# Decays of the scan's first two head pairs inside the second-to-last projection unit, the residual scaled on GpSimd, the router product turned round

## The chip, the cores and the metric

One of the eight cores of a Trainium2 chip runs the whole program. The metric is the device time of one execution in microseconds (us). Engines: PE is TensorE, DVE is VectorE, ACT is ScalarE, POOL is GpSimd, SP is SyncE, which here only issues weight DMAs.

## The reference, cut to what matters

Four layers over 256 tokens of width 1024; each is a mixer, a layer norm, a mixture-of-experts block (MoE) and a layer norm. Layers 0 and 3 have the scan mixer (SSD), layer 1 sliding-window attention (SWA), layer 2 chunk attention (CA).

```python
for i in range(DEPTH):                       # DEPTH = 4, kind = i % 3
    mix = (ssd_mixer, swa_mixer, chunk_attn_mixer)[i % 3](x, ...)
    x = layer_norm(ALPHA * x + mix, ...)
    x = layer_norm(ALPHA * x + moe_ffn(x, ...), ...)

# ssd_mixer
z, xbc, dt_raw = split(x @ w_in);  xs, bs, cs = silu(depthwise_conv(xbc))
decay = exp(where(causal, acs[l] - acs[s], -inf))          # 32 heads of 64 columns
y = einsum(cb, decay, xs * dt) + ...;  y = (y + d_skip * xs) * silu(z)
y = y * rsqrt(mean(y * y per group of 512 columns) + eps) * norm_w @ w_out
# chunk_attn_mixer: softmax(q k / 8 + rel_bias[:, clipped distance]) v
# moe_ffn
scores = sigmoid(t @ router_w)               # 16 experts in groups of four
# best group by its two highest scores, two experts of it, gates normalised
y = sum_e gates[:, e] * (silu(t @ w_gate[e]) * (t @ w_up[e])) @ w_down[e]
```

## The kernel before

Each engine has one hand-written instruction stream, and the streams meet in counting semaphores. Weights come through a ring of six 1 MB slots (`put`, issued by SP as a slot comes free); in a MoE the ring has twelve slots, six of them (`ring2`) over memory that the mixer uses as `arena`.

A projection goes by units of 256 weight columns, two tiles each. For every tile ACT writes the rounded high part (`tile_high`, L890), DVE the remainder (`tile_low`, L1220), and PE does 24 matmuls (`in_tile`, L422): high by high, low by high, high by low, for eight blocks of the contraction.

**The SSD mixer** has 20 units, numbered 0 to 19: twelve feed the convolution, the last eight give `silu(z)`. After units 15 to 18 PE turns the convolved x (L500) and DVE scales it (`scaled`). Then comes a loop over 16 column tiles c, of two heads each. For a head h, PE spreads its cumulative sums over a bank (`bc`, L482), ACT takes the exponential (`decay`, L965 and L966), DVE masks it (`products`, L1404), PE multiplies (`yh`, L515), DVE adds the skip (`gating`), POOL gates (`gated`, L1701), ACT and DVE split it into two parts (L897, L1225) and PE does the output product two tiles later (`out_part`, L539). `bc(0)` and `bc(1)` stand behind units 18 and 19, and in the loop `bc` is one pair of heads ahead. Every four tiles the four output banks are scaled and added to x by `group_sum` (L1428), which PE waits for before it starts the next group; `sumsq` (L526) is the mean square that the scaling needs. In tile 2 of the loop ACT multiplies x by ALPHA (L986). POOL writes the selectors of `bc` (`select`, L1692).

**Norms.** `norm` on DVE adds the residual by halves of 512 columns (L1249, L1252), takes statistics (L1262), POOL takes the root (L1725), and ACT and DVE write normalised rows. PE fills part of the time with matmuls of constants (L398), and turns x (L408).

**MoE.** PE multiplies the turned x by the router weights (L698), with x as the stationary operand and 16 columns moving, 32 matmuls. Then it multiplies x by ALPHA into the combine banks (L708), 16 matmuls for the second half of the tokens, and, once ACT's exponential (L1096) is there, 16 for the first. ACT writes the high part of x (L1094) ahead of the exponential, DVE the low part (L1546) ahead of the sigmoid (L1548) and the ranking that ends in `chosen` (L1561). Then come the positions (L712 to L716) and the one-hot matrices (L1580) with which x is gathered (L733).

**CA start.** The relative bias is loaded, reversed on DVE (L1464 to L1466), written to DRAM 64 times by POOL's queue (L1748), and read back as a skewed matrix (L1752) before the first logits. PE's fifth unit is the first of v (`v_half(8)`, L579), whose ring slot is refilled in this stage.

## Time and profile before

| | |
|---|---|
| median of 3 runs | 1317.3 us (1317.02 to 1317.35) |
| the profiled execution, its own time | 1318.21 us |
| its span, first to last instruction | 1316.1 us |
| PE, DVE, ACT, POOL busy | 92%, 47%, 40%, 8% |
| mean granted TensorE clock | 0.963 of full |
| DMA traffic | 298.12 MB, mean 227 GB/s |

The clock is that which the chip granted to TensorE: 1.00 is 2.4 GHz, 0.50 is 1.2 GHz. "Busy" leaves out semaphores and DMA issues. "Released by" tells which instruction ended the idle time before another. The profiled execution took 0.9 us more than the median; 2.1 us lie outside its span.

### The profile page before, as it was taken

How to read it: one execution, taken by the hardware profiler on the slowest of the kernel's cores; microseconds unless marked ns; L12 is line 12 of the kernel's file. 1: busy time of each engine (PE TensorE's matmuls, PEld its weight loads, DVE VectorE, ACT ScalarE, POOL GpSimd, SP SyncE). 2: the span in 40 equal slices, each digit the busy share in tenths (PEclk: the TensorE clock that was granted, in tenths of full speed). 3: DMA queues.
4: the chain of work that ended last, by engine and by line, in shares of the span. 5: the costliest groups of instructions: out<-in, count | busy, mean ns of one | idle time of the engine just before them, and what ended most of it. 6: DMA issues, size and time to landing. Idle time of an engine off the chain costs nothing.

```text
span 1316.1 us, 19271 instructions
## 1 busy us (share of the span) xinstructions
PE 1209.4 (92%) x7574; PEld 880.1 (67%) x7574; DVE 620.8 (47%) x1142; ACT 532.3 (40%) x1011; POOL 101.9 (8%) x195
## 2 busy tenths in 40 slices
PE   6999898899989889999879889999999989889995
PEld 6999776854448767444769767444799977675442
DVE  4895577511146653112625354112698667651114
ACT  3654554232235543222425344222555465433221
POOL 2000133000014000000000000000000023200000
PEclk8999899799999898999989998999999989979998
DMA  7444302869954156999464056999145420377990
GB/s 299 168 166 165 119 33 96 320 283 411 421 227 160 33 214 266 365 421 419 63 219 170 24 193 286 368 420 419 71 160 191 162 97 33 117 299 316 416 415 35
DMA packets 42397, 298.12 MB, mean 227 GB/s; under 512 B 4738, under 2 KB 4930, under 8 KB 7234
## 3 DMA queue, kind: packets, MB, share of 16 engines
q1 hardware_dynamic: 39744, 288.38, 55.4%
q0 software_dynamic: 2272, 8.06, 2.5%
q8 instruction: 61, 1.00, 0.3%
q10 hardware_dynamic: 290, 0.44, 0.1%
q14 instruction: 30, 0.25, 0.1%
HBM read 294.24 MB, written 2.62 MB: 226 GB/s over the span
## 4 chain that ended last, share of the span: by engine, by line
PE 77%; DVE 10%; ACT 6%; issue 4%; DMA 2%; POOL 1%; ACTq 0%; POOLq 0%; DVEq 0%
PE ps L422 21%; PE ps L751 17%; PE ps L778 9%; PE ps L733 5%; PE ps L788 4%; PE ps L539 4%; PE ps L579 3%; DVE tile_lo L1220 2%; PE ps L648 2%; PE ps L708 2%; PE ps L698 2%; ACT tile_hi L890 2%; PE ps L515 1%; DVE st L1262 1%; DMA ring<-in_ca_w_in 1%
## 5 line engine op out<-in xcount | busy, mean ns | idle before, releaser
L422 PE MATMUL ps<-xt_parts,tile_hi 128*128 128x256 f32 x1696 | 317.3, 287 | 11.7 <-DVE tile_lo L1220 6.7
L422 PEld LDWEIGHTS ps<-xt_parts,tile_hi 128*128 128x128 f32 x1696 | 270.0, 194 | 14.8 <-issue 6.3
L890 ACT ACTIVATE tile_hi<-ring 128x1024 fp32r<-128x1024 f32 x154 | 162.8, 1059 | 227.7 <-PE ps L422 153.5
L422 PE MATMUL ps<-xt_parts,tile_lo 128*128 128x256 f32 x848 | 241.6, 285 | 0.0
L1220 DVE TENSOR_TENSOR tile_lo<-ring,tile_hi 128x1024 fp32r<-128x1024 f32 x154 | 189.2, 1229 | 108.6 <-ACT tile_hi L890 108.3
L751 PE MATMUL ps<-ring,xg 128*64 128x512 f32 x1024 | 225.4, 592 | 0.0
L751 PEld LDWEIGHTS ps<-ring,xg 128*64 128x64 f32 x1024 | 73.3, 137 | 144.3 <-issue 142.6
L422 PEld LDWEIGHTS ps<-xt_parts,tile_lo 128*128 128x128 f32 x848 | 164.5, 194 | 0.0
L1619 DVE TENSOR_TENSOR y_lo<-ps,y_hi 128x512 fp32r<-128x512 f32 x64 | 44.3, 692 | 194.6 <-ACT y_hi L1133 194.6
L778 PE MATMUL ps<-ring,hT 128*64 128x512 f32 x512 | 116.9, 598 | 3.8 <-ACT hT L1128 3.8
L539 PE MATMUL ps<-tile_hi,lhs_parts 128*128 128x512 f32 x256 | 95.4, 416 | 12.6 <-DVE x L1428 8.1
L1603 DVE SCALAR_TENSOR_TENSOR hbuf<-sil,gate_slot,ps 128x256 f32<-128x256 f32 x32 | 15.4, 481 | 167.5 <-ACT sil L1121 167.0
L1121 ACT ACTIVATE sil<-ps 128x256 f32<-128x256 f32 x32 | 12.3, 384 | 194.4 <-PE ps L751 194.4
L1105 ACT ACTIVATE xg<-ps,ln_t 128x256 f32<-128x256 f32 x128 | 64.8, 560 | 39.4 <-PE ps L733 39.2
L778 PEld LDWEIGHTS ps<-ring,hT 128*64 128x64 f32 x512 | 33.9, 136 | 63.7 <-issue 54.8
L1725 POOL TENSOR_TENSOR rs<-rs,minus_half 128x1 f32<-128x1 f32 x16 | 8.8, 552 | 784.3 <-DVE rs L1267 784.3
L733 PE MATMUL ps<-disp,x_hi 128*128 128x256 f32 x256 | 59.3, 315 | 11.0 <-DVE disp L1580 7.4
L539 PEld LDWEIGHTS ps<-tile_hi,lhs_parts 128*128 128x128 f32 x256 | 48.1, 188 | 30.5 <-DVE lhs_parts L1225 11.6
L1133 ACT ACTIVATE y_hi<-ps 128x512 fp32r<-128x512 f32 x64 | 38.2, 597 | 72.7 <-PE ps L778 72.7
L1357 DVE SCALAR_TENSOR_TENSOR arena<-arena,par 128x256 f32<-128x256 f32 x144 | 63.3, 481 | 1.7
L733 PEld LDWEIGHTS ps<-disp,x_hi 128*128 128x128 f32 x256 | 41.9, 203 | 28.6 <-issue 16.2
L1404 DVE SCALAR_TENSOR_TENSOR heads_m<-heads_m,arena 128x384 f32<-128x384 f32 x64 | 40.2, 636 | 38.3 <-ACT heads_m L966 37.3
(242 smaller groups left out, 1678.2 us busy)
## 6 DMA issues: line engine op xcount, KB each, us to landing
ring<-in_moe_w SPq DMA_DIRECT2D x192, 1024.0 KB, 9.6
ring<-in_ssd_w_in SPq DMA_DIRECT2D x40, 1024.0 KB, 4.9
ring<-in_ssd_w_out SPq DMA_DIRECT2D x16, 1024.0 KB, 4.8
ring<-in_ca_w_in SPq DMA_DIRECT2D x12, 1024.0 KB, 14.3
ring<-in_swa_w_in SPq DMA_DIRECT2D x6, 1024.0 KB, 12.4
ring<-in_swa_w_out SPq DMA_DIRECT2D x4, 1024.0 KB, 5.1
ring<-in_ca_w_out SPq DMA_DIRECT2D x4, 1024.0 KB, 6.6
ln_gb<-in_ln_ffn_g POOLq DMA_DIRECT2D x4, 512.0 KB, 8.4
```

The source lines that it names most:

```text
L422: t = pe.matmul(ps[pg % 4][:, c * T:c * T + T], w[:, c, k * P:k * P + P], xt_parts[:, part, k, :], start=i == 0 and m == 0, stop=i == KT - ...
L539: t = pe.matmul(ps[4 + 2 * tt + half][:, :], lhs_parts[:, ct % LB, part, tt * P:tt * P + P], w[:, ct % 2, half * 512:half * 512 + 512], st ...
L733: t = pe.matmul(o, src[:, tt, k * P:k * P + P], disp[:, tt, 4 * q:4 * q + 4, :].rearrange("p e c -> p (e c)"), start=m == 0 and tt == 0, s ...
L751: t = pe.matmul(ps[0][e * CAP:e * CAP + CAP, :], xg[:, (p // 2) % 2, k, c:c + CAP], w[:, (k % 4) * 512:(k % 4) * 512 + 512], start=k == 0, ...
L778: t = pe.matmul(ps[1 + half][e * CAP:e * CAP + CAP, :], hT[:, f, e * CAP:e * CAP + CAP], w[:, c:c + 512], start=f == 0, stop=f == FT - 1)
L788: t = pe.matmul(ps[4 + 2 * tt + half][:, :], sel[:, p, tt * P:tt * P + P], y[:, p % 2, half * 512:half * 512 + 512], start=False, stop=Fal ...
L890: act.activation(hi, w, ACT.Copy).then_inc(S["tile_hi"], 1)
L1105: ins = act.activation(xg[:, q % 2, k, :], ps[kp if q == 0 else 3][:, (k % 2) * T:(k % 2) * T + T], ACT.Identity, scale=ln_t[:, 2 * L, 0, ...
L1220: dve.tensor_tensor(lo, w, hi.bitcast(F32), ALU.subtract).then_inc(S["tile_lo"], 1)
L1357: ins = dve.scalar_tensor_tensor(dst, src, w, dst, ALU.mult, ALU.add)
L1404: dve.scalar_tensor_tensor(mm_[:, h % HB, :], dec[:, h % HB, :], 1.0, cbm[:, h // HPG, :], ALU.min, ALU.mult)\
L1619: dve.tensor_tensor(y_lo[:, p % 2, c], ps[1 + half][:, :], y_hi[:, p % 2, c].bitcast(F32), ALU.subtract)\
```

## The change

- **Scan entry.** Unit 18's two tiles are cut in half; behind the first halves PE does `bc(0)` and `bc(1)`, then `bc(2)` and `bc(3)`. ACT does decays 0 and 1 ahead of `tile_high(38)`, and 2 and 3 ahead of `tile_high(39)`; DVE does the four products ahead of the two `tile_low`. They have buffers of their own. The turning and scaling of x, and layer 3's `x_step`, move up by one and two units.
- **Scan loop.** `bc` and `decay` are two pairs ahead, and the selectors with them; `yh(2)` comes first in tile 1.
- **x by ALPHA** moves from ACT to POOL, as one instruction ahead of `select(4)`: at the start of layer 0, and in layer 3 after its `x_step`.
- **Mixer ends.** The last `sumsq` goes ahead of `out_part(15, 0)`. The last two tiles' second token half is done by column halves, with a semaphore (`o_half`) between, and `norm` adds the first half before it waits for POOL's root.
- **MoE norm.** Statistics wait for each half of the combine alone (`c_part`); `tile_low(L + 1, 0)` moves from ahead of the statistics to ahead of the second `factors`.
- **Router.** The router weights become the stationary operand (16 columns) and x moves: 8 matmuls of 256 columns, an exponential of 16 x 256, and two transposes back, which stand behind the first 16 ALPHA matmuls; the sigmoid reads them.
- **CA bias.** Loading, reversing and the DRAM write move to layer 1; SP waits for that write before it refills `ring2` in layer 1's MoE.

```diff
@@ PE, ssd
                 for n in range(12, 20):
-                    project_in(L, n)
-                    if n >= 18:
-                        bc(n - 18)
-                    if n < 15:
+                    if n == 18:
+                        for c in range(2):
+                            in_tile(L, n, c, pg0 + n, (0, 4))
+                            bc(2 * c)
+                            bc(2 * c + 1)
+                            in_tile(L, n, c, pg0 + n, (4, KT))
+                    else:
+                        project_in(L, n)
+                    if not 14 <= n < 18:
                         continue
...
                 for c in range(CT_X):
-                    for e in (2 * c + 2, 2 * c + 3):
+                    if c == 1:
+                        yh(2)
+                    for e in (2 * c + 4, 2 * c + 5):
                         if e < NH:
                             bc(e)
...
                 out_part(CT_X - 2, 0)
+                sumsq(NG - 1)
                 out_part(CT_X - 1, 0)
-                sumsq(NG - 1)
-                out_part(CT_X - 2, 1)
-                out_part(CT_X - 1, 1)
+                for half in range(2):
+                    for ct in (CT_X - 2, CT_X - 1):
+                        out_part(ct, 1, (half,))
@@ PE, moe
-                    for tt in range(TT):
-                        t = pe.matmul(ps[4][:, tt * NE:tt * NE + NE], xT[:, k, tt * P:tt * P + P], w_rt[:, k, :],
-                                      start=i == 0 and tt == 0, stop=i == KT - 1 and tt == TT - 1, skip_group_check=True)
+                    t = pe.matmul(ps[4][0:NE, 0:T], w_rt[:, k, :], xT[:, k, :], start=i == 0, stop=i == KT - 1)
...
                         pe.wait_ge(S["rt_exp"], L + 1)
+                        for r in range(TT):
+                            t = pe.transpose(ps[1][:, r * NE:r * NE + NE], hbuf[0:NE, r * P:r * P + P], ident[0:NE, 0:NE])
+                        t.then_inc(S["rt_turn"], 1)
@@ ACT, ssd
                 for n in range(12, 20):
+                    if n == 18:
+                        decay(0)
+                        decay(1)
                     tile_high(L, 2 * n + 2)
                     if n <= 13:
                         silu_conv(n - 2)
+                    if n == 18:
+                        decay(2)
+                        decay(3)
                     tile_high(L, 2 * n + 3)
...
-                    if c == 2:
-                        if L > 0:
-                            act.wait_ge(S["x_new"], 4 * L)
-                        act.activation(x[:, :, :], x[:, :, :], ACT.Copy, scale=ALPHA).then_inc(S["x_scaled"], 1)
@@ DVE, norm
                 if mixer:
-                    residual(0)
+                    residual(0, (0, 1))
                 statistics(0, 0)
                 moments(0, statistics(0, 1))
                 if mixer:
+                    residual(1, (0,))
                     factors(0)
-                    residual(1)
                     statistics(1, 0)
+                    residual(1, (1,))
                 else:
                     statistics(1, 0)
                     factors(0)
                 moments(1, statistics(1, 1))
+                if not mixer and L < DEPTH - 1:
+                    tile_low(L + 1, 0)
                 factors(1)
@@ DVE, moe
-                dve.wait_ge(S["rt_exp"], L + 1)
-                link(dve.tensor_scalar(R(1), R(1), 1.0, None, ALU.add))
+                dve.wait_ge(S["rt_turn"], L + 1)
+                link(dve.tensor_scalar(R(1), ps[1][:, 0:TT * NE].rearrange("p (a e) -> p a e", a=TT), 1.0, None, ALU.add))
@@ POOL, ssd
                 for h in range(4):
                     select(h)
+                if L > 0:
+                    pool.wait_ge(S["x_new"], 4 * L)
+                else:
+                    pool.wait_ge(S["xt_ps"], 4)
+                pool.tensor_scalar(x[:, :, :], x[:, :, :], ALPHA, None, ALU.mult).then_inc(S["x_scaled"], 1)
+                select(4)
+                select(5)
@@ POOL, swa and ca
             def swa():
                 pool.wait_ge(S["xt_ps"], 4 * 3)
+                pool.dma_start(rel[0:AH, :], a["ca_rel_bias"][0]).then_inc(S["rel_in"], 16)
...
+                pool.wait_ge(S["rev_sb"], 1)
+                pool.dma_start(rev_dram, revx[0:AH, :].unsqueeze(1).to_broadcast([AH, CH, 384])).then_inc(S["rev_out"], 16)
             def ca():
                 pool.wait_ge(S["xt_ps"], 4 * 5)
-                pool.dma_start(rel[0:AH, :], a["ca_rel_bias"][0]).then_inc(S["rel_in"], 16)
-                pool.wait_ge(S["rev_sb"], 1)
-                pool.dma_start(rev_dram, revx[0:AH, :].unsqueeze(1).to_broadcast([AH, CH, 384])).then_inc(S["rev_out"], 16)
                 pool.wait_ge(S["rev_out"], 16)
```

## Rows read from the trace of the kernel before

**Rows 1.** The page's part 1, busy time of each engine and its share.
```profile
PE 1209.4 (92%) x7574; PEld 880.1 (67%) x7574; DVE 620.8 (47%) x1142; ACT 532.3 (40%) x1011; POOL 101.9 (8%) x195
```

**Rows 2.** Waits: who waited for whom, us in total, times, longest.
```profile
PE ps L539 <- DVE x L1428: 8.1, 12, 0.7
...
PE ps L579 <- DMA ring<-in_ca_w_in: 6.6, 1, 6.6
```

**Rows 3.** Layer 0's scan entry, chain and timelines: start, us, what [idle before, releaser].
```profile
141.11 5.77 PE ps L422 x48
...
148.52 1.28 ACT L965 ACT_TABLE_LOAD   x1
149.82 0.47 ACT L965 ACTIVATE heads_m<-ps,arena 128x256 f32<-128x256 f32 x1
...
150.60 1.31 PE L482 MATMUL ps<-acT,heads 128*128 128x256 f32 x4 [3.56 <-ACT heads_m L966]
...
160.76 0.57 PE L482 MATMUL ps<-acT,heads 128*128 128x256 f32 x4
```

**Rows 4.** Layer 0's first group boundary, DVE's timeline.
```profile
173.02 1.18 DVE L1404 SCALAR_TENSOR_TENSOR heads_m<-heads_m,arena 128x384 f32<-128x384 f32 x2 [2.52 <-ACT heads_m L966]
...
175.65 1.41 DVE L1428 SCALAR_TENSOR_TENSOR x<-ps,rms,x 128x512 f32<-128x512 f32 x2
```

**Rows 5.** Layer 0's mixer end, timelines of PE and DVE.
```profile
229.87 0.50 PE L539 MATMUL ps<-tile_hi,lhs_parts 128*128 128x512 f32 x1 [1.49 <-DVE lhs_parts L1225]
...
231.37 1.84 PE L526 MATMUL ps<-ones_g,arena 128*128 128x1 f32 x16
...
242.78 1.09 PE L408 MATMUL ps<-ident,x 128*128 128x128 f32 x8 [1.00 <-ACT x L909]
...
234.21 1.41 DVE L1249 SCALAR_TENSOR_TENSOR x<-ps,rms,x 128x512 f32<-128x512 f32 x2 [0.80 <-POOL rms L1696]
```

**Rows 6.** Layer 0's router, timelines of PE and DVE.
```profile
250.02 6.67 PE L708 MATMUL ps<-alpha_i,xT 128*128 128x128 f32 x32
256.44 0.26 PE L712 MATMUL ps<-chosen,triu_r 128*128 128x16 f32 x1
...
246.16 2.36 DVE L1546 TENSOR_TENSOR x_lo<-x,x_hi 128x1024 fp32r<-128x1024 f32 x2 [0.78 <-ACT x_hi L1094]
250.45 0.18 DVE L1548 TENSOR_SCALAR rt<-rt 128x32 f32<-128x32 f32 x1 [1.92 <-ACT rt L1096]
...
254.30 0.19 DVE L1561 SCALAR_TENSOR_TENSOR chosen<-rt 128x32 fp32r<-128x32 f32 x1
```

**Rows 7.** Layer 1's router, timelines of PE and DVE.
```profile
502.67 0.26 PE L712 MATMUL ps<-chosen,triu_r 128*128 128x16 f32 x1
...
494.08 2.36 DVE L1546 TENSOR_TENSOR x_lo<-x,x_hi 128x1024 fp32r<-128x1024 f32 x2 [0.79 <-ACT x_hi L1094]
```

**Rows 8.** Stretches: window, length, busy us of PE, PEld, DVE, ACT, POOL, clock, DMA.
```profile
246.00:248.00 2.00, 2.00 (x11) 2.00 (x11) 1.83 (x2) 1.08 (x2) 0.00 (x0) 0.50 1.01 426
...
670.60:673.00 2.40, 2.40 (x6) 1.95 (x7) 0.00 (x0) 0.00 (x0) 0.00 (x0) 0.50 1.08 263
```

**Rows 9.** The CA start, timelines of PE and POOL.
```profile
670.60 13.21 PE L579 MATMUL ps<-ring,xT 128*128 128x256 f32 x48 [6.60 <-DMA ring<-in_ca_w_in]
684.35 3.72 PE L579 MATMUL ps<-ring,xT 128*128 128x256 f32 x16
...
642.70 0.79 POOL L1748 DMA_DIRECT2D rev_dram<-arena  x1 [4.53 <-DVE arena L1466]
662.16 1.41 POOL L1752 DMA_DIRECT2D xdt<-rev_dram  x2 [18.67 <-DMA rev_dram<-arena]
```

**Rows 10.** Groups of POOL by form: busy us, mean ns | idle before.
```profile
L1701 POOL TENSOR_TENSOR sz<-arena,sz 128x256 f32<-128x256 f32 x32 | 25.0, 782 | 84.2 <-DVE arena L1396 84.2
L1741 POOL TENSOR_SCALAR xdt<-xdt 64x128 f32<-64x128 f32 x16 | 13.3, 833 | 1.3
```

**Rows 11.** Line L1220: durations in ns, least, median and most.
```profile
L1220 DVE TENSOR_TENSOR tile_lo<-ring,tile_hi x154: 1204/1225/1574, 17.3 to 1147.1; 128x1024 fp32r<-128x1024 f32 x154
```

More of the change, by code:

```diff
@@ L410, in turn_x, with in_tile @@
                             t.then_inc(S["xt_ps"], 1)
-            def in_tile(L, n, c, pg):
-                if c == 0 and pg >= 4:
+            def in_tile(L, n, c, pg, ks=(0, KT)):
+                if ks[0] == 0 and c == 0 and pg >= 4:
                     pe.wait_ge(S["proj_free"], pg - 3)
                 pe.wait_ge(S["tile_lo"], tile0(L) + 2 * n + c + 1)
-                for i, k in enumerate(K_ORDER):
+                for i in range(*ks):
+                    k = K_ORDER[i]
                     if n == 0 and c == 0 and i % 2 == 0:
@@ L528, in sumsq, with out_part @@
                     t.then_inc(S["ss_ps"], 1)
-                def out_part(ct, tt):
-                    if tt == 0 or ct >= CT_X - 2:
+                def out_part(ct, tt, halves=(0, 1)):
+                    if tt == 0:
                         pe.wait_ge(S["lhs_lo"], lhs0(L) + ct + 1)
                         pe.wait_ge(S["tile_lo"], out0(L) + ct + 1)
-                    for half in range(2):
+                    for half in halves:
                         if ct > 0 and ct % 4 == 0:
@@ L642, in pv, with out_part @@
                     t.then_inc(S["o_ps"], 1)
-                def out_part(ct, tt):
-                    for half in range(2):
+                def out_part(ct, tt, halves=(0, 1)):
+                    for half in halves:
                         for n, (part, w) in enumerate(((0, tile_hi), (0, tile_lo), (1, tile_hi))):
@@ L687, in attention @@
                 t.then_inc(S["o_tt0"], 1)
-                for ct in (6, 7):
-                    out_part(ct, 1).then_inc(S["tile_used"], 1)
+                for half in range(2):
+                    for ct in (6, 7):
+                        t = out_part(ct, 1, (half,))
+                        if half == 1:
+                            t.then_inc(S["tile_used"], 1)
+                    if half == 0:
+                        t.then_inc(S["o_half"], 1)
             def moe(L, g):
@@ L790, in combine @@
                                               skip_group_check=True)
-                        if p == NP - 1 and tt == 0:
-                            t.then_inc(S["c_tt0"], 1)
+                            if p == NP - 1 and (tt, half) != (1, 1):
+                                t.then_inc(S["c_part"], 1)
                     t.then_inc(S["comb_ps"], 1)
@@ L930, in softplus_ln, with decay @@
                     act.activation(dts[:, 5, :], dts[:, 4, :], ACT.Ln).then_inc(S["dt_ln"], 1)
+                def decay(h):
+                    act.wait_ge(S["bc_ps"], j * NH + h + 1)
+                    if h >= HB:
+                        act.wait_ge(S["m_sb"], j * NH + h - HB + 1)
+                    if h == 0:
+                        act.wait_ge(S["cum_sb"], 2 * (j + 1))
+                    o = ps[(pg0 + h % 2) % 4]
+                    act.activation(decay_of(h)[:, 0:T], o[:, 0:T], ACT.Exp, bias=dts[:, 7, h:h + 1])
+                    act.activation(decay_of(h)[:, T:SC], o[:, T:SC], ACT.Exp, bias=dts[:, 7, NH + h:NH + h + 1]).then_inc(S["dec_sb"], 1)
                 if L == 0:
@@ L1242, in residual @@
                             dve.wait_ge(S["x_new"], 4 * L)
-                    else:
-                        dve.wait_ge(S["tile_used"], tile0(L + 1))
-                    for half in range(2):
+                    for half in halves:
+                        if tt == 1 and half == 0:
+                            dve.wait_ge(S["o_half"], L + 1)
+                        elif tt == 1:
+                            dve.wait_ge(S["tile_used"], tile0(L + 1))
                         c = slice(half * 512, half * 512 + 512)
```

112 lines of the change are left out of this document (59 added, 53 removed).

## The prediction

> **What bounds the kernel.** I read the page's busy shares first: PE is busy for 92% of the span [rows 1]. So a gain has to come from PE's idle time, from PE work that goes, or from PE work done at half clock; the other 8% are 107 us. The waits show where they lie: in the scan loop PE waits for DVE's `group_sum` 12 times, 8.1 us together, and once for a weight slot, 6.6 us [rows 2]. The timelines around the edited places follow, with the granted clock by stretches, since an idle stretch may be paid twice.
>
> **Scan entry, twice.** PE's last unit begins at 141.11 and takes 5.77 [rows 3]. At 147.04 PE stops for 3.56 us: ACT has a tile and a silu to do, loads its table (1.28), and makes the first exponentials (0.47 and some 0.3 a head, taken as 0.7). Four `bc` matmuls then take 1.31, against 0.57 at 160.76, which is half clock [rows 3]. Now the change, in us from the start of unit 18 (s = 134.04, a unit of 5.77 and the 1.3 of `bc` and turnings ahead of 141.11). Four pairs of `bc` at 0.28 lengthen unit 18 to 6.9; unit 19, with no turnings ahead of it, ends at s + 12.7, where before it was s + 13.0. ACT has its silu of unit 17 done at s + 1.0, loads the table to 2.3, does decays 0 and 1 to 3.7 and the high tile to 4.8. DVE's low tile (1.2, [rows 11]) ends at 6.05, and PE wants it at 6.9. Decays 2 and 3 end at 6.7, the high tile at 8.0, the low one at 9.3, and PE wants it at 9.8. So the extra loads, Exp and then Silu again, are covered by 0.9 and 0.5 us. PE passes from unit 19 to `bc(4)`, `bc(5)` and `yh(0)` without a stop. ACT ends its last silu at 14.4, loads Exp to 15.7 and does decays 4 and 5 to 17.1; PE runs `yh(2)` at 14.4, `bc(6)` at 16.5, waits in pieces of at most 1.2, starts `out_part(0, 0)` at 19.4 and tile 3 at 23.1. Before, tile 3 began at 160.76 = s + 26.7. That is 3.6, and 0.5 more because a pair of `bc` less is still to be done: **4.1, times two layers 8.2**. Layer 3 is taken to be like layer 0. Bounds: if the clock drops anyway, PE's 3.5 us of work up to 19.4 costs more, 1.5 a layer; 4.6 if the waits vanish.
>
> The Trainium skill ("ScalarE: Activation LUTs", What ACT_TABLE_LOAD costs) puts a switch at about 2.7 us, a load of 1.28 and a drain of 1.38. Here the load is 1.28, and the exponential starts at 149.82, 0.02 after its end [rows 3], so I see no drain. By the page the first low tile would end 1.4 later and PE would stop for some 0.5 a layer, 1 us in all.
>
> **Scan loop.** At 173.02 DVE has waited 2.52 for a decay, and then comes too late to `group_sum` at 175.65 [rows 4]; PE stops 0.67 for it, twice at each of three boundaries and in two layers, the 8.1 of [rows 2]. With decays two pairs ahead, DVE's products start at 170.5, its low tile waits for ACT until 172.3, and `group_sum` can start at 174.5, 1.1 sooner; PE wants its bank at 175.9. The second wait of each boundary has only 0.1 to 0.2 us to spare, as DVE's work between the two is the same. Between 0 and 8.1 I take **6.0**. ACT's x by ALPHA goes from tile 2, where PE did not wait for it: nothing.
>
> **Mixer ends.** In layers 0 and 3 PE idles 1.49 ahead of `out_part(15, 0)`, and only then does `sumsq` for 1.84 [rows 5]. In that gap `sumsq` is nearly free: the later matmuls start 1.5 sooner. DVE's residual stood at 234.21 behind POOL's root; now `sumsq` ends at 230.1, the root at 231.1, and `out_part(15, 0)` at 231.6 releases it: 2.5 sooner. The residual half put under POOL's root saves one addition, 0.7 of the 1.41 for two [rows 5], less about 0.2 for the dependence. So the second turning of x, at 242.78, moves to 239.8: **3.0, times two**. In layers 1 and 2 only the addition is saved: **0.5, times two**. Together 7.0, between 5 and 7.5. In the MoE norm the statistics start 0.5 sooner, but a low tile of 1.2 now stands under POOL's root of 0.6 and the second `factors` is where it was: nothing.
>
> **Router, four times.** In layer 0 the product runs at clock 0.50 [rows 8], DVE starts the ranking at 250.45, and PE, behind its 32 ALPHA matmuls (6.67), starts the positions at 256.44 [rows 6]. Eight matmuls of 256 columns at 0.23 [rows 9] take 1.9, mostly while x is still being evacuated (until 245.4): they end at 245.9. The exponential waits for ACT's high part and is done at 247.5. At full clock the first 16 ALPHA matmuls take 1.8, to 247.7, and two transposes 0.3. DVE ends the low part at 246.16 + 2.36 = 248.5 [rows 6] and is the last to arrive. Its chain from L1548 to the end of L1561 is 254.49 - 250.45 = 4.0, so the positions start at 252.6 instead of 256.4: **3.8**. In layer 1 it is 494.08 + 2.36 + 4.1 = 500.5 against 502.67 [rows 7]: **2.1**. Layer 3 is like layer 0 and layer 2 like layer 1: **11.8**. If the clock falls as before, the ALPHA matmuls take 0.21 each [rows 6], DVE waits for the transposes, and the savings are 2.4, 2.0, 1.1 and 2.0: 7.5. I take the full clock, because it fell 1 to 3 us into a product of 16-column matmuls, and ALPHA matmuls did not keep it down (it was back at 0.99 before they ended).
>
> **CA start.** PE waits 6.60 for the slot of `v_half(8)` and then takes 13.21 for 48 matmuls, against 3.72 for 16 later, 0.23 each [rows 9]: the first stretch ran at 0.50 [rows 8], which cost 13.2 - 48 x 0.227 = 2.3. The slot's load was issued at 654.9 while the 64-fold write, issued at 642.70, held the DMA engines until POOL was released at 662.16 [rows 9]. With the write in layer 1 the skewed reads go out at about 638, 24 us sooner, and are through by 652; the load, at 5 us, lands by 660, and PE wants it at 664. **8.9**. The bound below is 0, if reads and gains take the write's place. In layer 1 the write has a stretch in which the DMA is nearly idle, and SP's new wait is 50 us behind it: nothing. POOL's queue there holds only the gains behind it, wanted a layer later.
>
> **x by ALPHA on POOL.** No row has 2048 elements on POOL. A two-input op of 256 takes 0.78, a one-input op of 128 takes 0.83 [rows 10]; scaled up in full they give 6.3 and 13.3, and both contain a fixed part. Take 3.5. In layer 0 it stands at 12.1, under DVE's first residuals and the first low tile, with nothing to cover them; in layer 3 at 1053, ahead of the low tile of unit 18's second half, which has 2 us to spare. DVE ops with two SBUF inputs are longer beside POOL: a low tile of 1.23 took 1.57 [rows 11]. I charge 1.5 and 1.0: **-2.5**, with bounds 0 and the third rival. Behind it in POOL's queue are `select(4)` and `select(5)`, wanted at s + 12.7: hidden up to 11 us.
>
> The Trainium skill ("SBUF — State Buffer", Who interferes with whom) says that VectorE and GpSimd hold a shared port pair as an exclusive lock for a whole instruction, so that a two-input VectorE op blocks until the GpSimd op ends. By it DVE's op at 13.4 would wait for all that is left, 2.2 of 3.5 us. The 1.57 against 1.23 agrees in kind.
>
> **Sum.** 8.2 + 6.0 + 7.0 + 11.8 + 8.9 - 2.5 = 39.4. The profiled execution took 1318.2, so 1278.8; the median was 0.9 less: 1277.9, rounded to **1278**.
>
> **Rivals.** *The clock falls in the new work too* (PE stands idle 2.6 us for the ranking, and in pieces at the scan entry): 4.3 and 2 x 1.5 less, **1285**. For it: it fell in all four routers. Against it: stops of 1.49 and 1.00 at the mixer's end [rows 5] did not lower it, and the new ones at the scan entry are no longer.
> *The slot's load still lands late*, behind reads and gains: 8.9 less, **1287**.
> *The loop stays DVE's*: 6.0 less, **1284**.
> *POOL's long op holds DVE*: at L1741's rate 13.3 us, which layers 0 and 3 pay with some 10 each less the 2.5 charged, **1296**. This same mechanism gives the other sign: each op would have to cost PE 21 us, which is from about 23 us of op on; no row comes near.
> *More than forecast*: the gathers behind the router also keep full clock (1.5 in three layers), the loop gives 8 and POOL costs nothing: **1269**.
>
> **Chances.** Forecast 0.45, clock 0.20, load 0.12, loop 0.10, POOL to 1296 0.06, POOL beyond the old time 0.02, more 0.05. A measurement of this kernel tells 0.2% (2.6 us) from no change. The range reaches from 1267 to 1292 and leaves out the POOL cases and mixtures. Faster by over 0.2%: 0.97; within: 0.01; slower: 0.02.
>
> **What would show it.** In the changed profile: no wait of PE above 1.3 us and no stretch at 0.50 between unit 19 and tile 3; L1428 nearly gone from PE's waits; `sumsq` ahead of the last wait; L698 with 8 matmuls, 1.00 beside it, and L1548 directly behind L1546; no PE wait for `ring<-in_ca_w_in`; POOL's L-line of ALPHA near 3.5 us with short waits of PE for `tile_lo` beside it. It is wrong if ACT's extra table loads reach PE through `tile_lo` in units 18 and 19, if POOL's op is over 8 us, or if the time saved in one wait turns up as DVE's or ACT's next one.

## The result and the profile after

The changed kernel takes 1299.8 us against 1317.3: ratio 0.987, 95% interval 0.985 to 0.989. The gain is 17.5 us where 39.4 were forecast, and the time lies 8 us above my range. All times in what follows are of fast runs; the one slow run among them all, of `g_fill` at 1303.9 us, is left out. The profiled execution has a span of 1298.2, 17.9 less than the 1316.1 of before. First the page's busy time, then PE's waits, after the change (us in total, times, longest):

```profile
PE 1201.1 (93%) x7518; PEld 864.9 (67%) x7518; DVE 634.5 (49%) x1142; ACT 534.7 (41%) x1013; POOL 136.1 (10%) x197
```
```profile
PE ps L744 <- DVE chosen L1603: 8.7, 4, 2.2
...
PE ps L497 <- ACT heads_m L973: 3.5, 8, 1.2
...
PE ps L558 <- DVE x L1474: 1.0, 2, 0.7
```

L1474 is the old L1428: its 8.1 us of [rows 2] are 1.0, and the wait of 6.6 for the CA slot is gone. New is 8.7 us ahead of the router's positions. The span splits as follows (from the timelines, each stage from its first PE instruction to the next stage's; the parts of a scan are taken at the same matmuls in both):

| stage | saved, us | forecast |
|---|---|---|
| layer 0 up to unit 18 / layer 3 up to unit 18 | -4.3 / -3.5 | POOL: -1.5 / -1.0 |
| scan entry, unit 18 to `out_part(1, 0)` | 2.1 / 0.1 | 4.1 / 4.1 |
| scan loop, from there to `out_part(15, 0)` | 4.4 / 3.8 | 3.0 / 3.0 |
| mixer ends of layers 0 / 3 | 3.0 / 3.1 | 3.0 / 3.0 |
| layer 1's mixer | -2.9 | 0.5 |
| layer 2's mixer with the CA start | 11.7 | 9.4 |
| routers, product to end of gather | 1.5, -0.3, -1.8, 1.3 | 3.8, 2.1, 2.1, 3.8 |
| starts of layers 1 to 3 | -0.9 | 0 |
| tail and rest | 0.5 | 0 |

**The router.** Timelines of PE, ACT and DVE in layer 1 after the change:

```profile
488.61 3.63 PE L728 MATMUL ps<-xT,w_rt 128*16 128x256 f32 x16 [0.46 <-ACT xT L908]
...
492.16 2.05 PE L740 MATMUL ps<-alpha_i,xT 128*128 128x128 f32 x16
492.27 0.37 ACT L1128 ACTIVATE hbuf<-ps 16x256 f32<-16x256 f32 x1 [0.92 <-PE ps L728]
494.14 0.29 PE L737 MATMUL ps<-ident,hbuf 16*128 16x16 f32 x2
...
494.48 0.19 DVE L1590 TENSOR_SCALAR rt<-ps 128x32 f32<-128x32 f32 x1 [1.68 <-PE ps L737]
...
498.60 0.28 PE L744 MATMUL ps<-chosen,triu_r 128*128 128x16 f32 x1 [2.18 <-DVE chosen L1603]
...
501.70 0.79 PE L765 MATMUL ps<-disp,x_hi 128*128 128x256 f32 x2 [1.97 <-DVE disp L1622]
```

The eight matmuls stand as 16 records and take 3.63, 0.45 each; I had put 0.23 on each, which is the time of a record. (The "32 matmuls" of the old product and the "16" of each half of ALPHA, ahead of the prediction, are records too: the kernel before issues 16 and twice 8.) So the exponential waits for the product, not for ACT, and ends at 492.64; then the transposes stand 1.5 us behind 16 ALPHA records. DVE begins its ranking at 494.48, 5.87 behind the product's start; in layer 1 before the change (L1548 at 497.09, product at 492.25) it was 4.84. The positions start at +9.99 instead of the old +10.42 of [rows 7], and I had said +8.3. PE is done early and stops for 2.18, and the positions and gather behind that stop run partly at half clock. Stretches from the product to the end of the gather, of before and of after (length, busy us of the engines, granted clock, DMA):

```profile
244.42:264.68 20.26, 18.25 (x102) 18.04 (x102) 10.91 (x35) 7.03 (x12) 0.00 (x0) 0.66 0.63 262
...
790.00:806.95 16.95, 15.14 (x101) 14.93 (x101) 11.00 (x35) 6.98 (x12) 0.00 (x0) 0.80 0.72 299
```
```profile
239.09:257.87 18.78, 14.60 (x87) 11.95 (x87) 10.92 (x35) 7.19 (x12) 0.00 (x0) 0.82 0.83 346
488.61:507.41 18.80, 14.65 (x87) 12.01 (x87) 11.01 (x35) 7.28 (x12) 0.00 (x0) 0.82 0.68 282
775.31:794.05 18.74, 14.73 (x88) 12.07 (x88) 11.02 (x35) 7.30 (x12) 0.00 (x0) 0.82 0.68 285
```

PE's busy time did fall by 0.4 to 3.7 us, and the mean clock rose to 0.82, where I had taken 1.00, but the stage lasts 18.7 to 18.8 us in all four layers, where the old one varied from 16.95 to 20.26.

**GpSimd's scaling.** The changed kernel's timelines at the start and in layer 3:

```profile
13.34 5.38 POOL L1755 TENSOR_SCALAR x<-x 128x2048 f32<-128x2048 f32 x1 [2.24 <-PE ps L421]
13.35 4.80 DVE L1217 TENSOR_TENSOR xt_parts<-xT,xt_parts 128x512 fp32r<-128x512 f32 x2
...
18.87 1.91 PE L459 MATMUL ps<-w_dt,xT 128*128 128x32 f32 x8 [2.59 <-DVE xT L1228]
...
1044.35 5.38 POOL L1755 TENSOR_SCALAR x<-x 128x2048 f32<-128x2048 f32 x1 [124.56 <-DVE x L1245]
...
1044.78 4.31 DVE L1251 TENSOR_TENSOR tile_lo<-ring,tile_hi 128x1024 fp32r<-128x1024 f32 x1 [0.52 <-ACT tile_hi L922]
...
1049.14 0.39 PE L436 MATMUL ps<-xt_parts,tile_hi 128*128 128x256 f32 x1 [1.36 <-DVE tile_lo L1251]
```

A low tile that takes 1.22 alone takes 4.31 here, and the first input tile starts at 21.95 instead of 18.54, 8.92 behind the layer's first product instead of 5.44.

**The low tile under POOL's root.** Timelines of the changed kernel at layer 1's start:

```profile
381.07 1.22 DVE L1251 TENSOR_TENSOR tile_lo<-ring,tile_hi 128x1024 fp32r<-128x1024 f32 x1
381.24 1.45 POOL L1772 TENSOR_TENSOR rs<-rs,minus_half 128x1 f32<-128x1 f32 x1 [1.35 <-DVE rs L1302]
...
382.73 0.16 DVE L1306 SCALAR_TENSOR_TENSOR nmr<-mv,rs 128x1 f32<-128x1 f32 x1 [0.43 <-POOL rs L1772]
```

The tile was to stand under a root of 0.6. The root begins 0.17 after the tile's start and ends 0.4 after its end, 1.45 in all; so `factors` comes later, and PE's start with it, by 0.35. Behind that the granted clock is 0.50, where before it was 1.00 (stretches of 5.7 us from the first input tile; two further ones in layer 1's output tiles, behind stops of 2.08 and 2.21; in all, this mixer has 16.4 us at half clock, where before it had 6.8):

```profile
386.78:392.50 5.72, 5.72 (x27) 5.72 (x28) 4.47 (x8) 1.98 (x5) 5.15 (x8) 0.50 0.10 13
457.50:461.00 3.50, 3.50 (x11) 2.68 (x9) 0.38 (x1) 0.26 (x1) 0.00 (x0) 0.54 0.57 164
464.20:467.80 3.60, 3.53 (x9) 2.82 (x10) 0.35 (x2) 0.00 (x0) 0.00 (x0) 0.56 0.00 0
```
```profile
393.34:399.00 5.66, 4.43 (x31) 3.93 (x32) 4.97 (x9) 2.76 (x4) 5.17 (x7) 1.00 0.00 0
```

**Scan entry and CA start.** The first output tile of layer 0 with the `yh` behind it, and the first product of v in layer 2, after the change:

```profile
157.41 0.79 PE L558 MATMUL ps<-tile_hi,lhs_parts 128*128 128x512 f32 x1 [0.47 <-DVE lhs_parts L1256]
...
160.27 1.12 PE L534 MATMUL ps<-heads_m,xdt 128*64 128x256 f32 x8
```
```profile
661.95 10.53 PE L605 MATMUL ps<-ring,xT 128*128 128x256 f32 x48
```

### The profile page after: what moved, and what is told of

Same layout as the page of the kernel before. It is cut to its first block, busy times and chain, and to the rows that moved or that the text cites. A ratio compares the mean times of both kernels' runs of the same rounds, so it can differ in the third digit from the quotient of the medians.

```text
span 1298.2 us, 19179 instructions
## 1 busy us (share of the span) xinstructions
PE 1201.1 (93%) x7518; PEld 864.9 (67%) x7518; DVE 634.5 (49%) x1142; ACT 534.7 (41%) x1013; POOL 136.1 (10%) x197
## 4 chain that ended last, share of the span: by engine, by line
PE 77%; DVE 10%; ACT 6%; issue 4%; POOL 2%; DMA 1%; POOLq 0%; DVEq 0%; ACTq 0%
PE ps L436 22%; PE ps L783 17%; PE ps L810 9%; PE ps L765 6%; PE ps L820 4%; PE ps L558 4%; PE ps L605 3%; PE ps L674 2%; DVE tile_lo L1251 2%; DVE st L1297 1%; ACT tile_hi L922 1%; PE ps L728 1%; PE ps L534 1%; PE ps L545 1%; ACT xdt L1062 1%
## 5 line engine op out<-in xcount | busy, mean ns | idle before, releaser
L436 PE MATMUL ps<-xt_parts,tile_hi 128*128 128x256 f32 x1696 | 321.7, 289 | 10.3 <-DVE tile_lo L1251 6.4
L436 PEld LDWEIGHTS ps<-xt_parts,tile_hi 128*128 128x128 f32 x1696 | 273.9, 197 | 12.3 <-issue 5.7
L1251 DVE TENSOR_TENSOR tile_lo<-ring,tile_hi 128x1024 fp32r<-128x1024 f32 x154 | 193.0, 1254 | 112.0 <-ACT tile_hi L922 111.5
L1645 DVE SCALAR_TENSOR_TENSOR hbuf<-sil,gate_slot,ps 128x256 f32<-128x256 f32 x32 | 15.4, 481 | 167.5 <-ACT sil L1152 167.0
L1772 POOL TENSOR_TENSOR rs<-rs,minus_half 128x1 f32<-128x1 f32 x16 | 11.5, 722 | 772.5 <-DVE rs L1302 772.5
L558 PEld LDWEIGHTS ps<-tile_hi,lhs_parts 128*128 128x128 f32 x256 | 48.9, 191 | 19.4 <-issue 4.4
L820 PE MATMUL ps<-y_hi,sel 128*128 128x512 f32 x128 | 51.5, 402 | 5.7 <-DVE y_lo L1661 5.7
## 6 DMA issues: line engine op xcount, KB each, us to landing
ring<-in_moe_w SPq DMA_DIRECT2D x192, 1024.0 KB, 10.2
```

Source lines behind the costliest of these rows:

```text
L436: t = pe.matmul(ps[pg % 4][:, c * T:c * T + T], w[:, c, k * P:k * P + P], xt_parts[:, part, k, :], start=i == 0 and m == 0, stop=i == KT - ...
L558: t = pe.matmul(ps[4 + 2 * tt + half][:, :], lhs_parts[:, ct % LB, part, tt * P:tt * P + P], w[:, ct % 2, half * 512:half * 512 + 512], st ...
L820: t = pe.matmul(ps[4 + 2 * tt + half][:, :], sel[:, p, tt * P:tt * P + P], y[:, p % 2, half * 512:half * 512 + 512], start=False, stop=Fal ...
L1251: dve.tensor_tensor(lo, w, hi.bitcast(F32), ALU.subtract).then_inc(S["tile_lo"], 1)
```

## The experiments

All times are medians, in us. The runs stand in four groups, each on one chip with its own runs of the kernel before. There the medians of single kernels scatter more than in the first comparison, so a profile's stages weigh as much as a median.

| run | us (lowest to highest) | ratio to before, 95% interval |
|---|---|---|
| `u_pool` | 1299.1 (1297.4 to 1301.1) | 0.985 (0.983 to 0.987) |
| `u_norm` | 1294.5 (1291.6 to 1303.9) | 0.985 (0.980 to 0.989) |
| `u_router` | 1294.6 (1289.7 to 1297.1) | 0.982 (0.979 to 0.986) |
| `u_bias` | 1308.0 (1303.5 to 1314.7) | 0.992 (0.990 to 0.995) |
| `d_router` | 1297.0 (1293.0 to 1297.8) | 0.985 (0.981 to 0.988) |
| `all3` | 1281.9 (1278.3 to 1283.9) | 0.973 (0.970 to 0.977) |
| `d_start` | 1301.6 (1296.1 to 1306.7) | 0.987 (0.984 to 0.991) |
| `two_fill` | 1287.0 (1286.4 to 1291.2) | 0.978 (0.975 to 0.980) |
| `two` | 1292.6 (1292.1 to 1295.9) | 0.982 (0.979 to 0.986) |
| `p_whole` | 1287.7 (1279.9 to 1291.9) | 0.977 (0.972 to 0.983) |
| `p_split` | 1283.4 (1276.8 to 1286.7) | 0.974 (0.969 to 0.978) |
| `e_fill` | 1282.3 (1277.4 to 1288.1) | 0.975 (0.969 to 0.980) |
| `n_only` | 1292.7 (1283.0 to 1294.5) | 0.978 (0.974 to 0.981) |
| `all3_b` | 1282.8 (1280.9 to 1290.0) | 0.972 (0.970 to 0.975) |
| `a_again` | 1301.0 (1298.3 to 1304.6) | 0.987 (0.984 to 0.989) |
| `g_fill` | 1284.5 (1276.5 to 1292.6) | 0.972 (0.968 to 0.976) |

### One part undone at a time

**u_pool.** ALPHA back on ACT:

```diff
-                pool.tensor_scalar(x[:, :, :], x[:, :, :], ALPHA, None, ALU.mult)...
+                    if c == 2:
+                        act.activation(x[:, :, :], x[:, :, :], ACT.Copy, scale=ALPHA)...
```

> The changed kernel with one part undone: the scaling of x by ALPHA is ScalarE's again, in the scan's tile 2. The computation is whole. Theory A (VectorE's two-input operations stand still for the whole 5.38 us of GpSimd's operation): the first input tile starts at 18.5 instead of 21.95 and layer 3 gains 1.4, so 1299.8 - 4.8 = 1295.0. Theory B (only the shared memory is slower, ScalarE's 2 us in the loop cost as much): 1298 to 1300. If ScalarE's operation now holds up the scan loop, which has its decays two pairs ahead, some 1 to 2 us come back: 1296 to 1297.

Measured 1299.1; the median decides for B. In its profile layers 0 and 3 are, from their first product to the router, 1.9 and 1.4 shorter (224.19 for 226.06, 224.21 for 225.58), but layer 3's MoE has a stretch at half clock that costs 4. Inconclusive by itself. The 18.5 that A put on the first input tile did not come either: it starts at 20.98. There nothing holds PE up but its own first product; the 32 records of it take 6.87, where they took 3.93 in the kernel before:

```profile
13.19 6.87 PE L459 MATMUL ps<-w_dt,xT 128*128 128x32 f32 x32
```
```profile
13.09 3.93 PE L444 MATMUL ps<-w_dt,xT 128*128 128x32 f32 x32
```

The ten profiles without the long operation fall in two groups: from this product's start to the first input tile they take 5.44 (`before`, `all3`, `all3_b`, `two`) or 7.79 (`u_pool`, `two_fill`, `p_split`, `e_fill`, `n_only`, `g_fill`); the eight with it take 8.9. So at the start the operation costs 3.5 in one kind of execution and 1.1 in the other.

**u_norm.** The low tile back ahead of the norm:

```diff
-                if not mixer and L < DEPTH - 1:
-                    tile_low(L + 1, 0)
                 factors(1)
...
                 g = moe(L, g)
+                if L < DEPTH - 1:
+                    tile_low(L + 1, 0)
                 norm(2 * L + 1, g)
```

> The changed kernel with VectorE's first low tile of the next layer put back ahead of the statistics in the norm behind the MoE; GpSimd's root then has no two-input VectorE operation beside it. The computation is whole. Theory A (the moved low tile is what lengthened the root from 0.55 to 1.45 us, shifted PE's stops and so put the first input tiles of layers 1 and 3 at half clock, 2.9 and 3.4 us): 1299.8 - 6 = 1293.8, root 0.55. Theory B (the clock falls there whatever the order, as the stops are the same length): 1299 to 1301, the first tiles of layers 1 and 3 still at 0.50.

Measured 1294.5, 5.3 less than the changed kernel; layer 1's mixer 98.6 instead of 101.8, with 1.7 us lost at half clock instead of some 8 (summed over stretches of 1 us: one less the granted clock, times PE's busy time). The root is back at 0.54. Layer 3's first input tile still has 3.4 us at 0.50, where the changed kernel has 10.2 us around it and the kernel before had 3.4. It is A, in the median, though its runs reach from 1291.6 to 1303.9.

**u_router.** Product, exponential and sigmoid as before the change.

> The changed kernel with the router product as it was: 16 matmuls of 16 columns, tokens stationary, no transposes. The computation is whole. Theory A (the product turned round is worth what the start-to-start times show, 1.95 + 0 + 0 + 1.9 = 3.8, less 2.9 that the gathers lost at half clock): 1299.8 + 0.9 = 1300.7. Theory B (my forecast, 11.8, was earned and lost elsewhere): 1308 or more. Theory C (the clock only moves its low stretch): the router's own stretch is at 0.50 again and the gathers at full clock in layer 2 only, 1299 to 1301.

Measured 1294.6: undoing the part I had priced at 11.8 us made the kernel 5 us *faster*. All three missed it. In layers 2 and 3 the old stage takes 15.4 and 15.3 (positions 8.8 after the product's start, gather 4.1 at full clock), in layers 0 and 1 18.6 and 18.5, against 18.7 each.

**u_bias.** Copies, write and load of the bias table back in layer 2.

> The changed kernel with the copies of the bias table, its 64-fold write and its load back at the start of layer 2. The computation is whole. Theory A (PE's wait of 6.6 for the slot and 2.3 of half clock return, with 2 us of VectorE copies and clock): 1299.8 + 11.2 = 1311.0. Theory B (the later parts of the layer absorb some of it): 1306 to 1309. Layer 1's mixer, 3.2 us slower in the changed kernel, gets them back only if the write there costs anything: then 1308.

Measured 1308.0; layer 2's mixer is 10.8 longer (149.78 for 139.01), as the forecast of the CA start had it. The median is 8.2 above the changed kernel, between A and B. Its eight runs go from 1303.5 to 1314.7 with mean granted clocks of 0.970 to 0.962: one and the same kernel, 11 us apart by clock.

### Filling PE's stops

**d_router.** The changed kernel with

```diff
+                for _ in range(8):
+                    pe.matmul(ps[3][:, :], ones_r[:, :], triu_r[...]..., start=True, stop=True)
                 pe.wait_ge(S["sel_sb"], L + 1)
```

and 6 more behind the positions.

> The changed kernel with 8 idle-filling matmuls of 512 columns (ones by a triangle, into a free bank, never read) between the ALPHA matmuls and the positions, and 6 more between the positions and the gather. The computation is whole. Theory A (the stop of 2.2 us that the turned product leaves ahead of the positions is what lowers the clock for the positions and the gather): the positions take 0.6 instead of 1.1 and the gather 4.0 instead of 5.8, so product to end of gather is 16.6 instead of 18.7, four times, 8 us less than the changed kernel. Theory B (the clock falls there after the dense work before, whatever PE does): 18.7 or more, as the 14 matmuls at half clock would then last beyond the waits.

A holds for the stage: 16.55 at a clock of 1.00. The four stages sum to 66.5 instead of 75.0. But half clock then comes in the MoE, in layers 1 and 2, for 2.4 and 1.3 us of time, and another 2.4 is lost in layer 0's mixer, ahead of anything that this edit touches. The d_router profile, layer 1, router stage and a stretch of the MoE behind it:

```profile
488.82:505.37 16.55, 15.88 (x101) 12.23 (x101) 11.02 (x35) 7.17 (x12) 0.00 (x0) 1.00 0.77 318
515.00:523.00 8.00, 7.32 (x35) 5.61 (x36) 1.71 (x3) 3.38 (x7) 0.00 (x0) 0.57 0.70 293
```

**d_start.** `DENSE = ((10, 6), (14, 4))`.

> The changed kernel with 6 more filling matmuls of 512 columns at each layer's start, between the first and the second group of transposes of x. The computation is whole. Theory A (the low clock at the first input tiles of layers 1 and 3 comes of PE's pieces of idle time there): with the gap filled the tiles of layers 1 to 3 start at 1.00, 2.9 + 2.9 + 5.1 = some 9 us less at half clock, less up to 0.5 a layer for matmuls beyond the gap: 1291 to 1293. Theory B (they are lost to the filling or the clock falls further on): 1299 to 1302.

1301.6: B, filling at the layer's start gains nothing.

**two_fill.** Scaling and low tile put back, router kept and filled, transposes earlier (`if tt == 1 and k == 4:` ahead of them).

> The changed kernel with the scaling and the low tile put back, the turned router product kept, its two transposes moved ahead by four ALPHA matmuls, filling matmuls of 512 columns ahead of the positions (8), behind them (6) and at each layer's start (4). The computation is whole. Theory A (the turned product is sound and only its stop costs clock): positions 1.0 sooner after the product than in the changed kernel, gather at 1.00, product to end of gather 15.6 four times, under the 15.4 to 18.6 of the old product: 1278 to 1283. Theory B (the fills don't hold the clock): 1290 or more.

1287.0, between A and B. Product to end of gather is 15.9 to 16.1 at full clock, but three MoEs are 2.5 longer. The transposes moved ahead bring the positions forward by 0.5, not 1.0.

**e_fill.** The next section's `all3`, with 5 + 2 such matmuls in the scan entry's stops.

> The run with all three parts put back (1281.9 us) with filling matmuls of 512 columns in the stops of the scan's entry: 5 ahead of the third pair's broadcast, 2 ahead of the first output tile. The computation is whole. Theory A (those stops lower the clock for the first output tile, 1.5 us a layer in two layers): the tile at 1.00, 1279. Theory B (the low clock follows from the long dense work before and only moves, as it moved into the MoE behind the filled router): 1281 to 1284, a stretch of 1.5 to 3 at 0.50 elsewhere in the loop.

1282.3. The first output tile is at full clock (1.6 us from start to `yh`, 2.9 in `all3`) and the entry 1.3 shorter in layer 0 and 1.4 in layer 3, but the total is that of `all3`. By the total it is B; by the stages it is A, for no stretch at half clock comes elsewhere in the loop, as B has it. What the total loses lies outside the edit: 2.4 at the start, in the first product, and 1.6 in layer 3's router, whose positions begin 12.05 after the product's start.

**g_fill.** `all3` with 6 between positions and gather.

> The run with all three parts put back, with 6 filling matmuls of 512 columns between the positions and the gather, where PE stands idle 1.8 us for the one-hot slots. The computation is whole. Theory A (that stop is what keeps the gather at 0.50 in two or three layers): gather 4.0 in all four, 3 us less, 1279. Theory B (the product's 16-column matmuls lower the clock and it stays low whatever follows): the fill at 0.50 lasts 2.8 and the gather starts 1 us late there, 1282 to 1284.

All four gathers at full clock (A), but two MoEs are 4.1 longer; 1284.5 against 1282.8 for `all3_b` on the same chip: no gain. Stretch of the MoE behind the filled gather of layer 2:

```profile
790.00:801.00 11.00, 10.32 (x43) 7.69 (x45) 2.21 (x5) 3.51 (x7) 0.00 (x0) 0.53 0.58 244
```

### Prices in a clean base

**all3** and, once more beside the changed kernel, **all3_b** and **a_again**. `all3` joins the edits of `u_pool`, `u_norm` and `u_router`; scan entry, decays ahead, mixer ends and bias write stay.

> The changed kernel without its three parts that paid nothing: ALPHA scaling back on ScalarE, VectorE's low tile back behind the MoE, router product as it was. Scan entry, decays two pairs ahead, mixer ends and the earlier bias write stay. The computation is whole. Theory A (the profiled stages add up: 3.3 for the scaling, 6 to 7 for the low tile, 7 for the router): 1299.8 - 17 = 1283, and below each single one. Theory B (the differences of the single ones were where the low clock happened to fall, not the parts): 1290 to 1295, no better than the router alone.

> The run with all three parts put back, once more, beside the changed kernel on one chip. The computation is whole. Both theories: 1279 to 1284; the ratio to the changed kernel tells how much the three parts cost together, 17 to 18 us if the first comparison, on two chips, was sound.

> The changed kernel unaltered, on the chip of the other runs. The computation is whole. If nothing depends on the chip: 1297 to 1303, and its low-clock stretches lie elsewhere than in the first profile if their place is a matter of the execution.

1281.9, and on one chip 1282.8 against 1301.0: 18.2 us. This version beats both kernels, the first by 2.7%. A holds: three of the parts cost 18 us, so the others gain some 36 together, for which I had forecast 30.1. No run of `all3` or `all3_b` (1278.3 to 1290.0) reaches one of the changed kernel (1298.3 to 1304.6). The two profiles on that chip are only 8.4 apart, but they are of the fastest execution of `a_again` and of the slowest of `all3_b`.

**two.** `all3` with the turned product.

> The changed kernel with the scaling and the low tile put back, the turned router product kept; with the run that has the old product too (1281.9 us) this prices the product alone. The computation is whole. Theory A (18.7 from product to end of gather in each layer, against 15.3 to 18.4 there): 1281.9 + 7.2 = 1289. Theory B (the product pays once the other two are gone, as I forecast 11.8): 1275 or less. Theory C (no difference beyond where the clock falls): 1280 to 1284.

1292.6, on another chip than `all3`: the product costs 10.7, not gains 11.8. A's direction, more than its size. Stretches of the router stage in `all3` (first two) and `two`:

```profile
477.14:492.48 15.34, 13.52 (x101) 13.30 (x101) 10.91 (x35) 6.99 (x12) 0.00 (x0) 0.89 0.82 342
761.60:779.92 18.32, 16.52 (x101) 16.30 (x101) 10.99 (x35) 7.04 (x12) 0.00 (x0) 0.72 0.69 286
```
```profile
480.62:499.31 18.69, 14.70 (x88) 12.05 (x88) 11.01 (x35) 7.29 (x12) 0.00 (x0) 0.82 0.67 281
768.62:786.66 18.04, 14.04 (x87) 11.39 (x87) 11.00 (x35) 7.21 (x12) 0.00 (x0) 0.91 0.71 297
```

The four stages sum to 67.7 in `all3` and 74.0 in `two`, 6.3 more; another 4.1 is half clock in `two`'s layer 3 MoE. Over all profiles without filling at the router, the four stages sum to 74.0 to 75.7 in the seven with the turned product, mean 74.9, and to 67.7 to 72.4 in the seven other versions with the old one, mean 69.8: 5.1 in the stages. The kernel before, too, has 75.7.

**p_whole** and **p_split.** `all3` with the scaling on GpSimd, in one operation and in eight of 256 columns:

```diff
+                for i in range(8):
+                    part = x[:, i // 4, (i % 4) * 256:(i % 4) * 256 + 256]
+                    pool.tensor_scalar(part, part, ALPHA, None, ALU.mult).then_inc(S["x_scaled"], 1)
```

> The changed kernel with the low tile and the old router product put back and the scaling left on GpSimd in one operation of 128 x 2048; with the run that has it on ScalarE (1281.9 us) this prices the scaling alone. The computation is whole. Theory A: first input tile at 21.9, VectorE's first residue 4.8 us long for two instead of 1.3, 3.4 us at the start and 1.4 in layer 3: 1286.7. Theory B (nothing to tell): 1280 to 1284.

> As the run with the scaling whole on GpSimd, but in 8 operations of 128 x 256. The computation is whole. Theory A (VectorE's operation with two inputs in SBUF waits for the END of a GpSimd operation, so it gets in between two short ones): no VectorE operation is over 1 us longer than alone, the first input tile at 20.0 or sooner: 1282 to 1284. Theory B (the two slow each other for as long as both have work, whatever the pieces): VectorE's residues stay 4.8 long for two, 1286 to 1288; more if each short operation adds a fixed part.

1287.7 and 1283.4. The start's timelines, whole and split:

```profile
13.54 5.38 POOL L1755 TENSOR_SCALAR x<-x 128x2048 f32<-128x2048 f32 x1 [2.42 <-PE ps L421]
13.54 4.80 DVE L1217 TENSOR_TENSOR xt_parts<-xT,xt_parts 128x512 fp32r<-128x512 f32 x2
```
```profile
12.99 8.39 POOL L1757 TENSOR_SCALAR x<-x 128x256 f32<-128x256 f32 x8 [1.89 <-PE ps L421]
13.00 1.78 DVE L1217 TENSOR_TENSOR xt_parts<-xT,xt_parts 128x512 fp32r<-128x512 f32 x2
```

VectorE's two residues take 1.32 in `all3`, 4.80 beside the one long operation and 1.78 beside the short ones, though GpSimd works longer in all. So VectorE waits for the end of the operation in progress: A. One figure of A is missed, the first input tile at 20.0 or sooner: it starts at 20.48, behind PE's own first product of 6.88. The median of `p_whole` over `all3` is 5.8, though on another chip, and its runs spread over 12 us; `p_split` is within 1.5 of `all3`. `p_whole` and `p_split` share a chip: 4.3 apart by medians, and by profiles 2.1 in layer 0 and 2.5 in layer 3, from the first product to the router.

**n_only.** `all3` with the low tile under the root.

> The run with all three parts put back (1281.9 us), but VectorE's low tile of the next layer left under GpSimd's root: with that run this prices the moved low tile alone. The computation is whole. Theory A (3.7 us in layer 1's mixer, 3.2 in layer 3's and 0.35 at each of three starts, as the profiles of the changed kernel and of that run differ there): 1289 to 1290, layer 1's mixer 101.5 long. Theory B (it costs 0.35 three times and the rest was where the low clock fell in those executions): 1281 to 1284.

1292.7 against 1282.8 on the same chip, 9.9: by the medians A, and more. By the stages it is less: layer 1's mixer 3.5, the ways to the next layers 1.0, layer 3 from its first product to the router 1.9, less 1.4 that layer 2's mixer gives back, 5.1 against `all3`'s profile; against that of `all3_b` it is 3.8, as layer 3 differs by 0.6 only. The rest is routers and layer 0, which the tile does not touch. Layer 1's mixer, `n_only` and `all3`:

```profile
384.89:486.53 101.64, 89.03 (x627) 75.80 (x627) 58.76 (x112) 52.27 (x138) 18.30 (x24) 0.92 0.47 140
```
```profile
379.04:477.14 98.10, 84.31 (x626) 71.48 (x626) 58.91 (x112) 52.22 (x138) 18.72 (x24) 0.98 0.49 145
```

The same matmuls keep PE busy 4.7 us longer, at 0.92 instead of 0.98, and less of it is idle: 101.64 against 98.10 in all. It is regular: of the profiles in which PE kept full clock through layer 0's MoE, the six with the tile under the root have 101.4 to 101.8 here, the eight of the other versions with it behind the MoE 98.1 to 98.6 (the kernel before 98.9). But it is not the tile as such: where half clock fell in that MoE, it was the other way (98.3 and 98.7 with the tile under the root in `d_start` and `u_bias`, 101.4 without in `two_fill`). And layer 2's mixer is 1.5 longer in seven of the eight.

## Why the prediction was wrong

**Where it failed.** Three parts that the forecast had at 9.3 together cost 18.2 (`a_again` against `all3_b`). Single prices, the first two against `all3` and the third against `all3_b`, are 10.7, 5.8 and 9.9 by medians; they sum to 26, more than the three together, and two of them compare chips. The stages give less: 5.1 for the router, with half clock in a MoE on top in some executions, 4.5 for the scaling in one operation instead of eight, 3.8 to 5.1 for the tile. So the shares are known less well than the sum.

- *Router, forecast 11.8, measured 0.7 by the stages, and a loss of 10.7 against the old form in a clean base.* The failing step is "Eight matmuls of 256 columns at 0.23 [rows 9] take 1.9": [rows 9] counts records, and these matmuls are two records each, 3.63. From there the rest follows: the exponential waits for PE, the transposes for ALPHA, and the ranking starts 1.7 behind the low part, which I had as the last to arrive. The second failing step is "I take the full clock". Product and ALPHA did run at 1.00, as argued; but PE, now done early, stops up to 2.18 for the ranking, and in every layer the clock is at half for part of positions and gather. I named that stop only in a rival's condition. That PE's stops ahead of the positions and ahead of the gather bring this half clock is shown by `d_router`: with both filled, positions and gather run at 1.00 in all four layers. The old product kept PE busy all through, slowly, and in half of the layers of `all3` came out at 15.3 to 15.6 against 18.7.
- *"a low tile of 1.2 now stands under POOL's root of 0.6 and the second `factors` is where it was: nothing".* The two don't overlap but exclude each other; root 1.45, PE's start 0.35 later, three times. What it cost beyond that, some 3.4 us in layer 1, came as half clock.
- *POOL's scaling, charged 2.5.* The size was off and the form: 5.38 us of operation, which VectorE's next operation with two SBUF inputs waits out but for the first instants: 3.5 at the start where PE's first product runs fast and 1.1 where it doesn't, and 1.4 in layer 3; 5.8 by medians. The rival with 13.3 us had the mechanism; the length lay between. [rows 11] had shown the sign of it, 1574 for 1225 ns, and I charged that instead of the whole length. The Trainium skill ("SBUF — State Buffer", Who interferes with whom) says that the two engines share a port pair as an exclusive lock, and that a VectorE instruction with two SBUF inputs contends for it with a GpSimd instruction that reads SBUF. `p_split` agrees: 4.80 falls to 1.78 with short operations.
- *Scan entry, forecast 8.2, measured 2.1 in layer 0 and 0.1 in layer 3 (1.8 there in `all3`, without POOL's operation).* The order came as worked out: table loads covered (each 1.28, the next activation at most 0.02 behind it), `out_part(0, 0)` at s + 19.2 for 19.4. But that tile runs at half clock, 2.86 to the next `yh` where `e_fill` has 1.58 at full clock. I had taken full clock here as well, on the ground that the new stops are no longer than ones that did not lower it; filled stops keep the clock up, so this step failed. The bound that I had named for it, 1.5 a layer, comes near, though the clock fell behind s + 19.4 and not ahead of it. The rest is the half us of the pair of `bc`, which shows up in the loop.

**Where it held.** Scan loop: 4.4 and 3.8, 8.2 for 6.0 forecast, of which 1.0 was booked under the entry; L1428's waits went from 12 to 2. Mixer ends: 3.0 and 3.1, as forecast. CA start, with layer 2's mixer end: 11.7 for 9.4, in two steps as said, the wait of 6.60, which is gone, and the half clock behind it, 10.53 for 13.21 in the same 48 records; `u_bias` takes 10.8 of it back. So the four parts that stay in `all3` were forecast at 30.1 and gave 36.8 (`all3_b` against its runs of before) or 34.8; some 4 to 8 of this are routers that happened on the shorter outcome.

**What stays open.** Which stretch falls to half clock. The changed kernel and `d_start` are the same through layer 0, and have it at different places: the one at 17 to 28, 157 to 161 and 249 to 257, the other besides at 68 to 72, to 165 for 161, and in the MoE from 270 to 281. One kernel profiled twice does not settle it: in `a_again` the stretches lie where they lay in the first profile of the changed kernel but for those in layer 1's mixer (442 to 449 and 463 to 466, for 437 to 441, 458 to 461 and 465 to 468), while `all3_b` has 65 to 69, which `all3` has not, and layer 0's router at 0.66 instead of 0.89, 20.2 us instead of 15.6. The Trainium skill ("TensorE: Matmul & The Clock Gate", What's actually happening) says that the count of slow matmuls of one and the same kernel varies with the phase of the clock gate at its start; `all3` and `all3_b` agree, whose first product takes 3.77 and 4.21. So the 3.4 us of layer 1 go with the tile's place where layer 0's MoE keeps full clock, but it is not shown how 0.35 us of delay brings them.

## What to carry to other kernels

Take a matmul's price from a row of its own operand types and check how many records one instruction has: a product turned round to fewer instructions can be longer. Shortening PE's work ahead of a wait for another engine can turn half-clock work into idle time plus half clock behind it; ask what ends the wait, and if it is not PE, nothing is won. Between VectorE and GpSimd "hidden under the other" is no cover when VectorE's operation has two SBUF inputs: price the whole length of the one that starts first, or cut it into pieces. And a change of many parts should be timed part by part: here half of the gain was given back by three of seven parts.

## What the runs showed that I had not expected

- Filling matmuls in a stop keep the clock at 1.00 there (16.55 us at 1.00 in `d_router`), but the total fell by less than the stages or not at all: in all three kernels filled at the router two or three MoEs had a stretch at half clock, 1.3 to 4.1 us each. Four kernels without that filling had such stretches too (`u_pool`, `u_bias` and `two` in one layer, `d_start` in two), so it is not shown that the filling brings them. All four have the turned product; none of the eight profiles with the old product and no filling there has one. What the two have in common is not shown either.
- One kernel's executions differ by up to 16 us (`g_fill`, 1276.5 at a mean granted clock of 0.979, 1292.6 at 0.963); for a single part of a few us one median of four runs says little, and the stages of the profiles say more.
- GpSimd scales 128 x 2048 in 5.38 us, but 128 x 256 takes 1.08 in the mean, waits for VectorE included: 8.4 and 8.5 for all eight.
